# A ring of 20 weight slots instead of 18, with the mixer's residual kept in DRAM during the expert loop

**Profiler page.** How to read it: one execution, slowest core, us unless ns; L and a number is a source line. 1 busy time by engine, 2 the same in 40 slices (tenths; PEclk the granted TensorE clock), 3 DMA queues, 4 the chain that set the end, 5 groups by cost and what they waited for, 6 DMA issues and landing times.

```text
span 1296.2 us, 22653 instructions
## 1 busy us (share of the span) xinstructions
PE 1260.8 (97%) x8126; PEld 643.5 (50%) x8127; DVE 531.7 (41%) x1518; ACT 257.5 (20%) x545; POOL 18.8 (1%) x32
## 2 busy tenths in 40 slices
PE   8999999999899999999999999999999999999886
PEld 6899888889433343343334334333433433433222
DVE  1366996244633343343334334333332433333224
ACT  2252003402211121122112112211111211111112
POOL 0010000003000000000000000000000000000000
PEclk8999999999999999999999999999999999999999
DMA  9956678098899999999999999299999999999995
GB/s 319 346 199 190 200 231 289 33 349 299 323 421 422 421 422 421 423 422 421 423 422 422 422 421 422 120 397 422 422 422 409 424 421 422 422 422 422 421 421 217
DMA packets 111375, 468.78 MB, mean 362 GB/s; under 512 B 8896, under 2 KB 57168, under 8 KB 62064
## 3 DMA queue, kind: packets, MB, share of 16 engines
q1 hardware_dynamic: 108992, 461.43, 89.0%
q0 software_dynamic: 1776, 6.73, 1.4%
q10 hardware_dynamic: 576, 0.18, 0.1%
HBM read 467.27 MB, written 1.05 MB: 361 GB/s over the span
## 4 chain that ended last, share of the span: by engine, by line
PE 79%; SPq 12%; DMA 5%; DVE 1%; issue 1%; ACT 1%; DVEq 0%; ACTq 0%
PE bank L1746 30%; PE bank L1777 16%; SPq L351 12%; PE bank L1304 10%; DMA ring<-in_w_gu 4%; PE bank L1703 4%; PE bank L1726 3%; PE bank L1346 2%; PE bank L1764 2%; PE bank L1645 2%; PE bank L1615 2%; DMA ring<-in_w_ada 1%; PE bank L1512 1%; PE bank L1524 1%; PE bank L1522 1%
## 5 line engine op out<-in xcount | busy, mean ns | idle before, releaser
L1746 PE MATMUL bank<-ring,oT 128*64 128x512 f32 x1584 | 351.5, 596 | 11.0 <-DMA ring<-in_w_gu 8.5
L1746 PEld LDWEIGHTS bank<-ring,oT 128*64 128x64 f32 x1584 | 112.6, 137 | 243.4 <-issue 218.3
L1777 PE MATMUL bank<-ring,oT 128*64 128x512 f32 x864 | 191.4, 595 | 0.0
L1242 DVE COPY gates<-bank 128x512 f32<-128x512 f32 x37 | 42.1, 1137 | 307.7 <-PE bank L1746 307.7
L684 ACT ACTIVATE gates<-bank 128x512 f32<-128x512 f32 x37 | 42.9, 1159 | 482.9 <-PE bank L1746 482.9
L1304 PE MATMUL bank<-hT,ring 128*128 128x256 f32 x512 | 114.9, 381 | 0.1
L1777 PEld LDWEIGHTS bank<-ring,oT 128*64 128x64 f32 x864 | 59.5, 136 | 109.4 <-issue 92.2
L1304 PEld LDWEIGHTS bank<-hT,ring 128*128 128x128 f32 x512 | 95.9, 190 | 15.4 <-issue 3.3
L1264 DVE TENSOR_TENSOR gates<-gates,mbx 128x512 f32<-128x512 f32 x37 | 25.6, 693 | 185.7 <-ACT gates L697 185.7
L691 ACT ACTIVATE oT<-zT 128x192 f32<-128x192 f32 (+1 forms) x111 | 38.3, 345 | 124.6 <-DVE zT L1255 124.6
L1703 PE MATMUL bank<-cst,qkv 128*128 128x64 bf16 x1776 | 57.7, 193 | 2.4
(11 more groups left out here) (345 smaller groups left out, 1266.8 us busy)
## 6 DMA issues: line engine op xcount, KB each, us to landing
ring<-in_w_gu SPq DMA_DIRECT2D x170, 1024.0 KB, 20.9
ring<-in_w_down SPq DMA_DIRECT2D x88, 1024.0 KB, 23.2
mod<-in_w_gu SPq DMA_DIRECT2D x22, 1024.0 KB, 23.9
ring<-in_w_ada SPq DMA_DIRECT2D x21, 1024.0 KB, 7.8
rows<-in_w_gu SPq DMA_DIRECT2D x21, 1024.0 KB, 24.6
hT<-in_w_gu SPq DMA_DIRECT2D x21, 1024.0 KB, 23.9
mod<-in_w_down SPq DMA_DIRECT2D x20, 1024.0 KB, 20.5
ring<-in_w_in SPq DMA_DIRECT2D x18, 1024.0 KB, 9.9
```

Source lines behind the costliest of these rows:

```text
L1242: v.tensor_copy(chunks(1), B[1][:, :].rearrange("p (v x f) -> p v x f", v=2, f=2)).then_inc(s["gu_v"], 1)
L1746: ins = pe.matmul(B[n][64 * half:64 * half + 64, :], xg[:, u * SLOTS:(u + 1) * SLOTS], w[:, half * F + n * 512:half * F + (n + 1) * 512], ...
L1777: ins = pe.matmul(B[2][64 * half:64 * half + 64, :], actT[:, f * SLOTS:(f + 1) * SLOTS], w[:, (f % 2) * D + half * 512:(f % 2) * D + (half ...
```

**Starting point.**

| what | value |
|---|---|
| time, median of 3 runs | 1298.86 us (1298.1 to 1301.27) |
| profiled execution: its time, its span | 1298.05 us, 1296.2 us |
| PE busy | 1260.8 us (97%) |
| DVE busy | 531.7 us (41%) |
| ACT busy | 257.5 us (20%) |
| HBM read, written | 467.27 MB, 1.05 MB |
| mean rate over the span | 361 GB/s |
| granted TensorE clock, mean | 0.994 |

**Task.**

```python
x = x + gate_m * rmsnorm(y, g_post_mix[l])        # x1, the mixer's residual
h = rmsnorm(x, g_pre_ffn[l]) * (1 + scale_f) + shift_f
y = routed_moe(h, ...)                            # 32 experts, top 4, float32
x = x + gate_f * rmsnorm(y, g_post_ffn[l])        # x1 is needed again here
...
def expert_block(args):
    tok, e = args
    gu = x[tok] @ w_gu[e] + b_gu[e]               # 1024 x 2048 weights
    gate = jnp.minimum(gu[:, :D_FF], SWIGLU_LIMIT)
    up = jnp.clip(gu[:, D_FF:], -SWIGLU_LIMIT, SWIGLU_LIMIT)
    act = (up + 1) * gate * jax.nn.sigmoid(SWIGLU_ALPHA * gate)
    return act @ w_down[e] + b_down[e]            # 1024 x 1024 weights
```

**Change tried.** The ring has 20 slots. Slot 18 is `xs`; slot 19 is a stretch of 2048 columns of `cst` behind the identity matrix, so what lived there in the loop moves to `sm` and `wrt`. The residual is written to DRAM before the loop and read back into the slot of unit 364 once that unit is used. The loops are written out for five experts in a turn, six turns and two experts behind, so that a turn's 60 units are a multiple of 20. To make room for semaphores, three of them are merged into others.

```diff
-RING = 18
+RING = 20
-GROUP = 3
+GROUP = 5
 LAPS = GROUP * UPE // RING
+HEAD_UNITS = 18
...
+    x1_dram = nc.dram_tensor("x1_kept", (S, D), F32, kind="Internal").ap()
...
-        lv = const("level")
-        posj = lv[:, 0:NT * JC]
+        sgat = small(168, NT * SLOTS // 2).bitcast(BF16)
+        posj = small(232, NT * JC)
...
-        identw = lv[:, 384:384 + IW].bitcast(BF16)
+        joff = small(232 + NT * JC, JC)
+        identw = wrt[:, 0:IW].bitcast(BF16)
...
-            return (hT[:, :], rows[:, :], mod[:, D:3 * D], mod[:, 3 * D:5 * D], mbx[:, 0:2 * D], gv[0])[i - OWN]
+            return (hT[:, :], rows[:, :], mod[:, D:3 * D], mod[:, 3 * D:5 * D], mbx[:, 0:2 * D], gv[0], xs[:, :], cst[:, P:P + UNIT])[i - OWN]
+
+        KEEP = (NE - 2) * UPE + 4
+        assert KEEP + RING >= NE * UPE
+        x1_end = slot(KEEP % RING)
...
+            sp.wait_ge(s["x1"], 2 * NT)
+            sp.dma_start(x1_dram.rearrange("(t p) d -> p t d", p=P), xs[:, :].rearrange("p (t d) -> p t d", t=NT)).then_inc(s["x1_move"], 16)
             sp.wait_ge(s["h2"], 4)
...
             load((OWN + 5) // UPE, OWN + 5)
+            sp.wait_ge(s["x1_move"], 16)
+            sp.wait_ge(s["hss"], 4 * NT)
+            load((OWN + 6) // UPE, OWN + 6)
+            sp.wait_ge(s["pos_ps"], 3)
             sp.wait_ge(s["tab_v"], 1)
+            load((OWN + 7) // UPE, OWN + 7)
             group(0, RING, GROUP)
...
+            jobs = sp.value_load(table[0:1, NE - 1:NE], min_val=1, max_val=MAXJ)
+            sp.wait_ge(used[KEEP % UPE], jobs)
+            sp.dma_start(x1_end.rearrange("p (t d) -> p t d", t=NT), x1_dram.rearrange("(t p) d -> p t d", p=P)).then_inc(s["x1_move"], 16)
...
-                sp.dma_start(out[t * P:(t + 1) * P, c:c + 512], xs[:, t * D + c:t * D + c + 512]).then_inc(s["out_d"], 16)
+                sp.dma_start(out[t * P:(t + 1) * P, c:c + 512], x1_end[:, t * D + c:t * D + c + 512]).then_inc(s["out_d"], 16)
...
+            dve.wait_ge(s["x1_move"], 32)
             settle_end()
...
-                    v.scalar_tensor_tensor(out=xs[:, a], in0=final[:, a], scalar=rsc[:, 10 + t:11 + t], in1=xs[:, a],
+                    v.scalar_tensor_tensor(out=x1_end[:, a], in0=final[:, a], scalar=rsc[:, 10 + t:11 + t], in1=x1_end[:, a],
```

More of the change, by code:

```diff
@@ L214, in build @@
         bdn = mbx[:, 2 * D:2 * D + 512]
-        lv = const("level")
-        posj = lv[:, 0:NT * JC]
+        sgat = small(168, NT * SLOTS // 2).bitcast(BF16)
+        posj = small(232, NT * JC)
         posj3 = posj.rearrange("p (t j) -> p t j", t=NT)
-        joff = lv[:, NT * JC:(NT + 1) * JC]
-        sgat = lv[:, 256:256 + NT * SLOTS // 2].bitcast(BF16)
-        identw = lv[:, 384:384 + IW].bitcast(BF16)
+        joff = small(232 + NT * JC, JC)
+        identw = wrt[:, 0:IW].bitcast(BF16)
         identw3 = identw.rearrange("p (t x) -> p t x", t=NT)
@@ L227, in build @@
             ada_ps ada_a row_v proj conv ract a_read sq_k ss_ps rn_v rtn nb_ps qk_n ba_ps ba_sb bat_ps ax axe g_ok cum_ps
-            cum_a cum_v tr_ps ktok gcb_ps dt_v dt_a egb_a bb_ps kk_ps lt_v qk_v l_ps t1_v a_ps m_v x_ps tt_v
+            cum_a cum_v tr_ps ktok gcb_ps dt_v dt_a bb_ps kk_ps lt_v qk_v l_ps t1_v a_ps m_v x_ps tt_v
             uw_ps uw_a ws_ps vn_v o_ps o_a st_ps s_v ro_a ro_v ot_ps oa_v rope_v sc_ps mx_v p_a pn_v pt_ps
-            pt_a ob_ps ob_a mod_a mod_v ya_ps ya_v mix_ps mix_v mix_q xss hss hb0 eps_in pch x1 h2 hb1 h2t_ps h2t lg_ps lg_v ex_a
-            sel_v pos_ps y_rdy wts_v wt_ps wt_a tab_v selg gat xg_a gu_a gu_v
+            pt_a ob_ps ob_a mod_a mod_v ya_ps ya_v mix_ps mix_v mix_q xss hss hb0 pch x1 h2 hb1 h2t_ps h2t lg_ps lg_v ex_a
+            sel_v pos_ps y_rdy wt_ps wt_a tab_v selg gat xg_a gu_a gu_v
             trn g_rdy sg_rdy act_v ctr c_a y_a sc fss fsr fo out_d vch ach scratch_dead bgu_in
-            const2_in selw ktv""".split()
+            const2_in selw ktv x1_move""".split()
         s = {n: sem(n) for n in names}
@@ L289, in slot @@
                 return ring[:, i * UNIT:(i + 1) * UNIT]
-            return (hT[:, :], rows[:, :], mod[:, D:3 * D], mod[:, 3 * D:5 * D], mbx[:, 0:2 * D], gv[0])[i - OWN]
+            return (hT[:, :], rows[:, :], mod[:, D:3 * D], mod[:, 3 * D:5 * D], mbx[:, 0:2 * D], gv[0], xs[:, :], cst[:, P:P + UNIT])[i - OWN]
+        KEEP = (NE - 2) * UPE + 4
+        assert KEEP + RING >= NE * UPE
+        x1_end = slot(KEEP % RING)
         def landed_count(g):
-            return 16 * (g // RING + 1) + (16 * ROUNDS if g % RING < MIX_RING else 16)
+            return 16 * (g // RING + 1) + (16 * ROUNDS if g % RING < MIX_RING else 16 if g % RING < HEAD_UNITS else 0)
         STAGES = 4
@@ L420, in _ @@
             pool.memset(rows[:, 0:P], 0.0).then_inc(s["zeros"], 1)
-            pool.memset(eps128, EPS).then_inc(s["eps_in"], 1)
+            pool.memset(eps128, EPS).then_inc(s["zeros"], 1)
             pool.wait_ge(s["proj"], turns("k0"))
@@ L470, in _ @@
             act.activation(silc.rearrange("p (k n) -> p k n", n=32)[:, :, 0], ccol, ACT.Silu).then_inc(s["silu_c"], 1)
-            act.wait_ge(s["eps_in"], 1)
+            act.wait_ge(s["zeros"], 3)
             act.activation(mstat[:, 0:1], eps128[:, 0:1], ACT.Sqrt).then_inc(s["ach"], 1)
@@ L536, in decay_exp @@
                     act.wait_ge(s["ss_ps"], 2)
-                act.activation(tile(egb, t), B[6][:, :], ACT.Exp).then_inc(s["egb_a"], 1)
+                act.activation(tile(egb, t), B[6][:, :], ACT.Exp).then_inc(s["dt_a"], 1)
                 act.activation(tile(DT, t), tile(DT, t), ACT.Exp).then_inc(s["dt_a"], 1)
@@ L680, in _ @@
             act.sem_inc(s["sg_rdy"], 3)
-            act.activation(mstat[:, 6:7], const("ones")[:, 0:1], ACT.Sigmoid).then_inc(s["ach"], 1)
+            act.activation(mstat[:, 6:7], ident[:, 0:1], ACT.Sigmoid).then_inc(s["ach"], 1)
             with act.Fori(0, J) as j:
@@ L701, in _ @@
             act.activation(wtT, B[0][:, 128:256], ACT.Copy).then_inc(s["wt_a"], 1)
-            act.activation(mstat[:, 0:1], const("ones")[:, 0:1], ACT.Sqrt).then_inc(s["ach"], 1)
+            act.activation(mstat[:, 0:1], ident[:, 0:1], ACT.Sqrt).then_inc(s["ach"], 1)
             for i in range(2 * NT):
@@ L874, in lower @@
             def lower(t):
-                dve.wait_ge(s["dt_a"], t + 1)
+                dve.wait_ge(s["dt_a"], 2 * t + 2)
                 chain(v.tensor_tensor(heads4(tile(LT, t)), heads4(tile(DT, t)), over_heads(const("strict")), ALU.mult))
@@ L884, in lower @@
                 v.tensor_tensor(tile(QK, t), tile(DT, t), B[4 + t][:, :], ALU.mult).then_inc(s["qk_v"], 1)
-                dve.wait_ge(s["egb_a"], t + 1)
+                dve.wait_ge(s["dt_a"], 2 * t + 2)
                 chain(v.tensor_tensor(heads4(tile(qd, t)), heads4(qT)[:, :, t * P:(t + 1) * P], heads4(tile(egb, t)), ALU.mult))
@@ L1169, in _ @@
                 e = slice(t * NE, (t + 1) * NE)
-                v.tensor_scalar(wts[:, e], ex[:, e], misc[:, 2 + t:3 + t], None, ALU.mult).then_inc(s["wts_v"], 1)
+                v.tensor_scalar(wts[:, e], ex[:, e], misc[:, 2 + t:3 + t], None, ALU.mult).then_inc(s["tab_v"], 1)
             dve.sem_inc(s["gu_v"], 1)
@@ L1206, in _ @@
             chain(v.tensor_tensor(wp3[2], tmp, wp3[1], ALU.subtract))
-            dve.wait_ge(s["tab_v"], 2)
+            dve.wait_ge(s["tab_v"], 4)
             J = dve.value_load(table[0:1, NE:NE + 1], min_val=NE, max_val=MAXJ)
@@ L1466, in decay_rows @@
                     pe.wait_ge(s["dt_v"], 1)
-                    pe.wait_ge(s["egb_a"], 1)
+                    pe.wait_ge(s["dt_a"], 1)
                 for h in range(H):
@@ L1796, in _ @@
             J = pe.value_load(table[0:1, NE:NE + 1], min_val=NE, max_val=MAXJ)
-            pe.wait_ge(s["wts_v"], 2)
+            pe.wait_ge(s["tab_v"], 3)
             for i in range(2 * NT):
```

**Predicted.** The prediction took TensorE and the weight transfers to run neck and neck, with the transfers setting the end. It summed 1298.9 - 5.0 (two units' lead) - 0.5 (stray wait) = 1293.4 us, range 1290.8 to 1299.0 us.

**After the run.** Change in run time: +1.8%.

The changed kernel took 1322.24 us (1321.66 to 1326.25), the kernel before 1298.48 us in the same runs: a ratio of 1.0183, 95% interval 1.0169 to 1.0198. It is slower by 24 us; the forecast was 1293.4 us.

A forecast was written before the change was run, and what follows sets the result against it.

The forecast's parts named there:

- What bounds the kernel: Expert loop: TensorE and weight transfers neck and neck, transfers at 422 GB/s; near the end TensorE waits and transfers set the end.
- a standstill of the transfers near 830 us: Around 820 to 840 us all slots are full and transfers stop while TensorE works on; nothing gives this time back.
- What two slots are worth: After the transfers' standstill: transfers run two units further ahead, 2 x 2.48 = 5.0 us, and everything behind shifts by that.
- a stray wait: Before the transfers' standstill: the earlier lead takes away at most a wait of under 1 us; 0.5 us in the sum.
- The residual and the constants: Residual's 1 MB store before the loop, load behind the last weights, about 2.5 us: neither on the path; constants not priced.
- The longer turn: Expert loop's body of five experts: no term in the sum, priced only as the way to a slower kernel.
- the rival: TensorE waits 2.5 us for instructions each turn, some four before the standstill: 10 us against 5.5, 1303 us; slower 0.08.

The follow-up runs named there:

- its control with 18 slots: The kernel before with TensorE's loop over turns written out in full, nothing else changed: 1302.08 us, ratio to before 1.0019.

**Why the prediction was wrong.**

The main cause of the measured slowdown: a turn of five experts is longer than TensorE can keep, so at each of five jumps back to the start of the turn it stands for 4.8 to 5.0 us until its code is loaded, 24.5 us in all, and then works at half clock for 3 to 6 us. The code loaded in the run grew from 22 to 70 packets. A kernel with the old ring and six experts in a turn took 1320.56 us against 1299.43 us, with 71 packets, and the changed kernel with TensorE's turns written out, so that it never jumps back, took 1294.69 us instead of 1322.24 us.

**What bounds the kernel.** The prediction read TensorE and the weight transfers as neck and neck, a standstill of the transfers near 830 us, and an end set by the transfers. That was right: before the change TensorE waited 12.5 us for weights, 11.7 us of it from 1160 us on.

**What two slots are worth.** It put two units of 2.48 us, 5.0 us, that stay as a lead from the restart after the standstill, and up to 0.5 us for a stray wait. The mechanism held: with TensorE's turns written out in both, 20 slots took 1302.08 to 1294.69 us, 7.4 us less. In the traces 5.0 us of it are the two units and 1.7 us an earlier restart, because short waits for weights before it are gone. So the stray wait was put too small, for that pair of kernels; the kernel before had 0.8 us of such waits there, and its restart came at 842.48 us, 1.6 us behind the 840.93 us of 20 slots without jumps.

**The residual and the constants.** It said that neither is on the path. Without the jumps all of that is in the kernel that is 4.7 us faster than before, and 7.4 us faster than its control with 18 slots, so it costs nothing that shows.

**The longer turn, the step that failed.** The sum had no term for the longer turn, and no reason why it should be nothing. It stood as the rival, with 2.5 us for a turn, four turns before the standstill, 10 us and 1303 us, inside a chance of 0.08 for slower. The 2.5 us were taken from the first entry of the loop, where the code follows on in a straight line; a jump back to code that is gone costs twice that, 4.9 us, and then TensorE's clock, which fell to its lower level in the standstill. Behind the five jumps the 64 matmuls took 16.80, 16.22, 15.98, 15.35 and 15.53 us instead of 13.90 us, 10.4 us together. So a jump is some 7 us, not 2.5.

The rival also let only the jumps ahead of the transfers' standstill near 830 us count in full, and put four there. There were three: the first load behind that standstill went out at 863.01 us, against 840.93 us without jumps, 22.1 us for three jumps, 7.4 us each. The fourth counted in full as well, because all slots are full once more near 1015 us, where the transfers stand again: the first load behind that went out at 1019.53 us against 991.09 us, 28.4 us for four jumps, which is about the whole 27.9 us between the spans. The fifth, at 1122.62 us, added nothing: its 6.5 us were taken up by TensorE's waits for weights, which are 4.8 us instead of 9.7 us, and by nine passes fewer behind such a wait, 0.2 us each. With turns of ten experts both jumps lay ahead of that second standstill of the transfers and both were kept: 1307.62 us, a span 14.1 us longer than without jumps.

The prediction gives no reason for its small chance. The kernel before jumped back nine times without a gap, but that shows only that a turn of three stays on the engine; how near to the limit a turn of three is can't be told from the absence of gaps.

**How long is too long.** Turns of three jump back nine times for nothing, and so do turns of four, seven times, in a kernel with 16 slots that loads 21 packets of code; five, six and ten pay at each jump. One expert's code is about 23 KB, an estimate from packet rows: written out, the kernel before loads 60 packets instead of 22 for 27 more copies, 38 x 16.4 KB / 27. By this estimate the limit lies between 92 KB (four) and 115 KB (five) in a turn. The Trainium skill says in "Runtime: NRT & Kernel Launch", section "Instruction fetch mechanics", that TensorE has 128 KiB for instructions, refilled in blocks of 16 KiB. The packets of 16.4 KB agree, and a limit somewhat below 128 KiB fits. The same section says that "a taken branch whose target isn't in the current 2-page window" waits for its page. The standstills agree, the window doesn't: two pages of 16 KiB are less than a turn of three, about 69 KB by the estimate, whose jumps cost nothing. The measurement decides.

**The clock.** After a standstill of 4.8 to 5.0 us without matmuls the granted clock is 0.50, its level of 1.2 GHz, for 3 to 6 us of matmuls and then 1.00. In that time they lose 1.5 to 2.9 us. That TensorE falls from 2.4 to 1.2 GHz when idle is also what the Trainium skill says in "TensorE: Matmul & The Clock Gate", in the section "Part 1: The HAM clock gate".

Open is why TensorE's code written out costs the kernel before 2.7 us (ratio 1.0019, interval 1.0009 to 1.0028), without a standstill. More code is loaded, 0.98 MB against 0.36 MB, and the waits for weights are longer; the link between the two was not tried. The loss arises behind 992 us, where the two kernels are still level.

**What to carry to other kernels.**

When a change makes the body of a hardware loop longer, work out how much code one turn holds, from the packets of code of the kernel with its loop and of the same kernel written out, and price each jump back of a turn that doesn't fit: here 4.9 us of standstill and some 2 us of slow clock. Where the turn must be that long because a ring's period asks for it, write the loop out or make the turns few; here that turned +24 us into -5 us. Look for the last point where the buffer is full before you say which standstills the transfers can make good: here it was near 1000 us and not near 830 us. A buffer's lead is worth its units times the transfer time from the last point where the buffer is full, and only if the other engine waits for it later.

**What the runs showed of the hardware.**

- TensorE's code streams in beside its work at no standstill when it runs straight: 60 packets, 0.98 MB, and one first wait of 2.2 us (20 slots). At a jump back to a turn of five, six or ten experts it stands for 4.8 to 5.2 us. With a turn of three or four it doesn't.
- The price is the same for a turn of ten as for one of five (4.8 and 4.9 us against 4.8 to 5.0 us): it doesn't grow with the turn.
- The weight transfers kept their 419 GB/s while TensorE waited for code.
- After such a standstill TensorE's matmuls run at a granted clock of 0.50 for 3 to 6 us, and the 64 matmuls that usually take 13.90 us take 15.35 to 16.80 us in the changed kernel.
